# Attention and feed-forward in one program block: first output weights split beside the last two heads

## The edit

`attend` and `network` no longer have blocks of their own: `attend` returns one function for each engine, with a hook `beside` at the end of each step, and `network` runs them in its block. Its tensors lie at fixed places in memory that attention has finished with by then, and its PSUM banks are attention's. The loads start once the last keys are made. Pieces 0 to 3 get their high parts on ScalarE in steps 50, 52, 54 and 56; pieces 0 to 2 their low parts on VectorE in steps 54, 58 and 66, piece 3 on GpSimd in step 67. In step 67 (after the last head's last values) TensorE makes seven of the eight blocks of three w_o tiles; the eighth, which needs heads 6 and 7, follows once the last mix is there. The sampled row's part of the mix moves from the end of attention to its start, and of pieces 0 to 9 VectorE takes the low parts of 0, 1, 2, 4, 6, 9 in place of 0, 3, 6, 9.

```diff
-def attend(nc, g, keep, mixh):
-    with ExitStack() as ctx:
+def attend(nc, g, keep, mixh, ctx):
+    if True:
...
-        block = ctx.enter_context(nc.Block())
-
-        @block.gpsimd
-        def _(pool):
+        def on_pool(pool, beside):
             pool.tensor_copy(keep.k_lo[1][NOPE:QK, :], f32(keep.k_lo[0][NOPE:QK, :])).then_inc(ropes_p, 1)
+            pool.wait_ge(row_hi, 1)
+            pool.wait_ge(ropes_p, 1)
+            pool.tensor_tensor(mixh_lo[:, :, PQ:NT], keep.o_s[:, :, :], f32(mixh_hi[:, :, PQ:NT]), ALU.subtract).then_inc(row_lo, 1)
...
+                beside(pool, i)
...
+LOW_BY_DVE = [0, 1, 2, 4, 6] + list(range(9, 78, 3))
+EARLY_HIGH = (6 * PER_HEAD + 2, 6 * PER_HEAD + 4, 6 * PER_HEAD + 6, 7 * PER_HEAD)
+EARLY_LOW = (6 * PER_HEAD + 6, 7 * PER_HEAD + 2, len(UNITS) + 2)
+
+O_ORDER = (4, 5, 6, 7, 0, 1, 2, 3)
+O_EARLY = 3
...
         @block.sync
         def _(sp):
+            sp.wait_ge(left.keyed, 4 * GROUPS)
...
-                if n == 2:
-                    sp.dma_start(res[:, :, :], g["x_res"]).then_inc(res_in, 16)
+                if n == 3:
                     sp.dma_start(pe_raw[:, :, :], g["pe_t"]).then_inc(pe_in, 16)
                     sp.dma_start(taps[:, :, :], g["taps"]).then_inc(const_in, 16)
                     sp.dma_start(hist[:, :, :], g["conv_hist"]).then_inc(const_in, 16)
+                    sp.wait_ge(left.scored, 7 * PER_HEAD)
+                    sp.dma_start(res[:, :, :], g["x_res"]).then_inc(res_in, 16)
...
-            for n in range(3):
-                weight(n)
+            def beside(pool, i):
+                if i == len(UNITS) + LAG:
+                    pool.wait_ge(left.scored, len(UNITS))
+                    weight(3)
+                    pool.wait_ge(wlo_p, 1)
+
+            left.pool(pool, beside)
...
-            for n in range(3):
-                weight(n)
+            def beside(act, i):
+                if i in EARLY_HIGH:
+                    weight(EARLY_HIGH.index(i))
+
+            left.act(act, beside)
...
+            def beside(dve, i):
+                if i in EARLY_LOW:
+                    dve.wait_ge(left.scored, (6 * PER_HEAD, 7 * PER_HEAD, len(UNITS))[EARLY_LOW.index(i)])
+                    weight(EARLY_LOW.index(i))
...
+            def mixed_tile(n, ks):
+                hi, lo = tiles(w_hi, n), tiles(w_lo, n)
+                for k in ks:
+                    if n == 0 and k < 4:
+                        pe.wait_ge(left.mix_lo, 2 * k + 2)
+                        pe.wait_ge(left.row_lo, 1)
+                    mm = product(pe, out_bank("o", n)[:, 0:NT], (hi[:, k, :], lo[:, k, :]), mixes[k], k == O_ORDER[0], k == O_ORDER[-1])
+                if ks[-1] == O_ORDER[-1]:
+                    mm.then_inc(mixed, 1)
+
+            def beside(pe, i):
+                if i == len(UNITS) + LAG:
+                    for n in range(O_EARLY):
+                        wait_low(pe, n)
+                        wait_free(pe, "o", n)
+                        mixed_tile(n, O_ORDER[:-1])
+
+            left.pe(pe, beside)
             pe.wait_ge(blank, 1)
             for n in range(NW):
                 kind, i = STREAM[n]
+                if n < O_EARLY:
+                    mixed_tile(n, O_ORDER[-1:])
+                    if n == O_EARLY - 1:
+                        first_total(0)
+                    continue
                 wait_low(pe, n)
...
-                if kind == "o" and i == 1:
-                    first_total(0)
...
-            with nc.cleanup_on_exit():
-                attend(nc, g, keep, mixh)
-        with nc.cleanup_on_exit():
-            network(nc, g, keep, mixh)
+            with nc.cleanup_on_exit(), ExitStack() as last:
+                network(nc, g, keep, mixh, attend(nc, g, keep, mixh, last), base, last)
```

More of the change, by code:

```diff
@@ L75, in sem @@
         return self.nc.alloc_semaphore(name=f"{self.tag}_{name}")
+class Kept:
+    pass
 def f32(ap):
@@ L932, in attend @@
         scaled, mix_hi, mix_lo = sem("scaled"), sem("mix_hi"), sem("mix_lo")
-        row_hi = sem("row_hi")
+        row_hi, row_lo = sem("row_hi"), sem("row_lo")
         def slot(h):
@@ L990, in _, with on_act @@
                         .then_inc(mix_lo, 1)
[L991 to L998, removed]
+                beside(pool, i)
+        def on_act(act, beside):
             def keys(pr, c):
@@ L1012, in _ @@
             act.activation(ident_r[:, :], keep.ident[:, :], ACT.Copy).then_inc(ident_hi, 1)
+            act.activation(mixh_hi[:, :, PQ:NT], keep.o_s[:, :, :], ACT.Copy).then_inc(row_hi, 1)
             for kind, n in OPENING2:
@@ L1053, in _, with on_dve @@
                     act.activation(mixh_hi[rows, h // 2, 0:PQ], o[rows, :], ACT.Copy).then_inc(mix_hi, 1)
-            act.activation(mixh_hi[:, :, PQ:NT], keep.o_s[:, :, :], ACT.Copy).then_inc(row_hi, 1)
-        @block.vector
-        def _(dve):
+                beside(act, i)
+        def on_dve(dve, beside):
             dve.memset(f32(neg[:, :, :]), 0.0).then_inc(blank, 1)
@@ L1122, in _, with on_pe @@
                        .then_inc(scaled, 1)
-        @block.tensor
-        def _(pe):
+                beside(dve, i)
+        def on_pe(pe, beside):
             made = {"keys": 0, "turn": 0, "spread": 0}
@@ L1264, in _ @@
                     spread_inverse(done)
+                beside(pe, i)
+        left = Kept()
+        left.pool, left.act, left.dve, left.pe = on_pool, on_act, on_dve, on_pe
+        left.banks = ps_m + [ps_k[1]] + ps_s + [ps_o[0]]
+        left.ps_sum, left.ps_sq = ps_k[0], ps_o[1]
+        left.keyed, left.key_lo, left.reduced, left.scored, left.expd = keyed, key_lo, reduced, scored, expd
+        left.used, left.scaled, left.inverted, left.row_lo, left.mix_lo = used, scaled, inverted, row_lo, mix_lo
+        return left
 BIG = FT // 2 * P
@@ L1278 @@
 FIRST_TILE = {"o": 0, "e": KD, "g": 2 * KD, "up": 3 * KD, "down": 3 * KD + 2 * FT}
-def network(nc, g, keep, mixh):
-    with ExitStack() as ctx:
-        ar = Arena(nc, ctx, "ff")
[L1284 to L1290, removed]
+Q_AT, WK_AT, SLOT0_AT, SLOT1_AT, SLOT2_AT, C_AT, V_AT, REST_AT = 0, 16896, 25088, 41472, 57856, 74240, 107008, 173568
@@ new lines @@
+PIECE_F = 4 * BIG
+PLACES = {
+    "r": Q_AT, "w_lo2": Q_AT + 8960, "pe_hi": Q_AT + 14592,
+    "w_lo0": WK_AT, "ones": WK_AT + 5632, "tails": WK_AT + 6144, "rstd": WK_AT + 6848,
+    "w_lo1": SLOT0_AT, "res": SLOT0_AT + 5632,
+    "w_lo3": SLOT1_AT, "emb": SLOT1_AT + 5632,
+    "w_hi0": SLOT2_AT, "w_hi1": SLOT2_AT + PIECE_F, "w_hi2": SLOT2_AT + 2 * PIECE_F, "w_hi3": SLOT2_AT + 3 * PIECE_F,
+    "raw0": SLOT2_AT + 4 * PIECE_F, "raw1": SLOT2_AT + 5 * PIECE_F, "raw2": SLOT2_AT + 6 * PIECE_F, "raw3": SLOT2_AT + 7 * PIECE_F,
+    "pe_raw": C_AT + 28672, "taps": C_AT + 30912, "hist": C_AT + 31616, "gained": C_AT + 31968, "live": C_AT + 32320, "eps": C_AT + 32384,
+    "h_hi": V_AT, "h_lo": V_AT + 24640, "x_hi": V_AT + 49280, "pe_lo": V_AT + 58240, "seed": V_AT + 60480, "sig": V_AT + 63296,
+    "x_lo": REST_AT, "cv": REST_AT + 8960, "h": REST_AT + 13440}
@@ new lines, with network, sb @@
+LOW_BY_DVE = [0, 1, 2, 4, 6] + list(range(9, 78, 3))
[3 more added lines that the diff above has]
+O_EARLY = 3
+def network(nc, g, keep, mixh, left, base, ctx):
+    if True:
+        ar = Arena(nc, ctx, "ff")
+        sem = ar.sem
+        def sb(name, shape, dt=F32):
+            return nc.alloc_sbuf_tensor_at("ff_" + name, shape, dt, offset=base + PLACES[name])
+        raw = [sb(f"raw{i}", [P, BIG]) for i in range(RAWS_F)]
+        w_hi = [sb(f"w_hi{i}", [P, BIG], F32R) for i in range(RAWS_F)]
+        w_lo = [sb(f"w_lo{i}", [P, BIG], F32R) for i in range(RAWS_F)]
+        res, r, emb = (sb(name, [P, KD, NT]) for name in ("res", "r", "emb"))
+        x_hi, x_lo = sb("x_hi", [P, KD, NT], F32R), sb("x_lo", [P, KD, NT], F32R)
@@ L1291, in network @@
         pe_raw = sb("pe_raw", [P, 2, NT])
-        pe_hi, pe_lo = pair("pe", [P, 2, NT])
-        h_hi, h_lo = pair("h", [P, FT, NT])
+        pe_hi, pe_lo = sb("pe_hi", [P, 2, NT], F32R), sb("pe_lo", [P, 2, NT], F32R)
+        h_hi, h_lo = sb("h_hi", [P, FT, NT], F32R), sb("h_lo", [P, FT, NT], F32R)
         rstd = sb("rstd", [P, NT])
@@ L1304, in network @@
         mean_sq = sig[:, 0, :]
-        banks = [bank(f"b{i}") for i in range(BANKS_F)]
-        ps_sum, ps_sq = bank("sum"), bank("sq")
+        banks, ps_sum, ps_sq = left.banks, left.ps_sum, left.ps_sq
         mixes = [(t[:, k, :], l[:, k, :]) for t, l in (mixh, (keep.mixp_hi, keep.mixp_lo)) for k in range(4)]
@@ L1329, in by_dve @@
         def by_dve(n):
-            return n % 3 == 0
+            return n in LOW_BY_DVE
         def wait_low(eng, n):
+            done_d = sum(k <= n for k in LOW_BY_DVE)
             if by_dve(n):
-                eng.wait_ge(wlo_d, n // 3 + 1)
+                eng.wait_ge(wlo_d, done_d)
             else:
-                eng.wait_ge(wlo_p, n - n // 3)
+                eng.wait_ge(wlo_p, n + 1 - done_d)
         def wait_used(eng, n):
@@ L1351, in wait_free @@
```

(63 more changed lines are left out.)

## What the kernel has to compute

```python
def layer(x, pe, ...):
    z = x @ w_in
    q_a, c_raw, kr_raw, u = jnp.split(z, [...], axis=-1)
    ...
    o = prompt_attention(qf, k, kv[..., QK_NOPE:], pos)          # 8 heads x 64
    pool_out = pool_mix(u_ext, n_hist, pos0, w_pool, s_pool)     # 512 wide
    mix = jnp.concatenate([o.reshape(B, T, MLA_WIDTH), pool_out], axis=-1) @ w_o
    x1 = layer_norm(ALPHA * x + mix, ln1_g, ln1_b)
    ffn, new_conv = conv_ffn(x1, conv_hist, w_up, w_dw, b_dw, w_down)
    ple = jax.nn.sigmoid(x1 @ w_pg) * (pe @ w_pe)
    x2 = layer_norm(ALPHA * x1 + ffn + ple, ln2_g, ln2_b)
    return x2, c, kr, new_pool, new_conv
```

## Where the time went without the edit

| | before |
|---|---|
| time, median of 2 runs | 646.23 us (646.02 to 646.44) |
| the profiled execution's own time | 646.82 us |
| its span on the slowest core (core 2) | 645.2 us |
| spans of the 8 cores | 637.4 to 645.2 us |
| TensorE matmul busy | 550.0 us (85%) |
| VectorE, ScalarE, GpSimd busy | 63%, 51%, 51% |
| TensorE in slices 21 and 22 of 40 (323 to 355 us) | 6 and 3 tenths busy |
| its granted clock in the same slices | 8 and 5 tenths |
| DMA in slices 11 to 21 (161 to 339 us) | 0 tenths in each |

### Its profile

One profiled execution on the slowest core, in us unless ns is written; L12 is line 12 of the kernel. 1 busy time (PEld: TensorE's weight loads), 2 busy tenths in 40 slices (PEclk: granted clock), 3 DMA queues, 4 the chain that ended last, 5 costly groups with the idle time before them and its releaser, 6 DMA issues. The chain is left out here.

```text
span 645.2 us, 12715 instructions; the slowest of 8 cores (637.4 to 645.2 us)
## 1 busy us (share of the span) xinstructions
PE 550.0 (85%) x3911; PEld 517.8 (80%) x3911; DVE 406.6 (63%) x782; ACT 330.9 (51%) x640; POOL 329.5 (51%) x255
## 2 busy tenths in 40 slices
PE   2795686788799999999963986999999999999980
PEld 2695676788677888888843975999999999999980
DVE  3298287968466474757520889677787888742315
ACT  3442255354555766566642457466656656633303
POOL 3463253463100445353643678957666666865724
PEclk9999879688899899899985986999999999999995
DMA  5850632334000000000007642556555655655202
GB/s 158 251 177 7 124 96 82 111 95 150 6 0 2 2 1 2 2 2 2 2 2 234 211 135 67 140 193 192 168 161 169 182 167 200 190 188 174 84 0 71
DMA packets 23686, 67.72 MB, mean 105 GB/s; under 512 B 6715, under 2 KB 8596, under 8 KB 23494
## 3 DMA queue, kind: packets, MB, share of 16 engines
q1 hardware_dynamic: 23622, 66.93, 34.2%
HBM read 65.30 MB, written 1.61 MB: 104 GB/s over the span
## 5 line engine op out<-in xcount | busy, mean ns | idle before, releaser
L1420 POOL TENSOR_TENSOR ff_w_lo<-ff_raw,ff_w_hi 128x1024 fp32r<-128x1024 f32 (+1 forms) x52 | 137.0, 2640 | 48.1 <-ACT ff_w_hi L1491 48.0
L85 PE MATMUL ff_b<-ff_x_hi,ff_w_hi 128*128 128x280 f32 x416 | 123.1, 296 | 5.9 <-POOL ff_x_lo L1469 4.3
L87 PE MATMUL ff_b<-ff_x_lo,ff_w_hi 128*128 128x280 f32 x416 | 122.7, 295 | 0.0
L86 PE MATMUL ff_b<-ff_x_hi,ff_w_lo 128*128 128x280 f32 x416 | 122.6, 295 | 0.0
L982 POOL TENSOR_TENSOR at_p_lo<-at_p,at_p_hi 128x264 fp32r<-128x264 f32 x64 | 56.5, 890 | 89.2 <-ACT at_p_hi L1035 86.9
L1491 ACT ACTIVATE ff_w_hi<-ff_raw 128x1024 fp32r<-128x1024 f32 (+1 forms) x78 | 87.1, 1119 | 24.8 <-PE ff_b L87 22.8
L85 PEld LDWEIGHTS ff_b<-ff_x_hi,ff_w_hi 128*128 128x128 f32 x416 | 79.6, 191 | 6.9 <-issue 6.9
L85 PE MATMUL tk_b<-keys_keys,tk_ring_hi 128*128 128x288 f32 (+2 forms) x184 | 61.7, 335 | 26.7 <-DVE tk_c L586 12.5
L86 PEld LDWEIGHTS ff_b<-ff_x_hi,ff_w_lo 128*128 128x128 f32 x416 | 79.7, 192 | 0.0
L87 PEld LDWEIGHTS ff_b<-ff_x_lo,ff_w_hi 128*128 128x128 f32 x416 | 79.5, 191 | 0.0
L316 POOL TENSOR_TENSOR tk_ring_lo<-tk_raw,tk_ring_hi 128x1024 fp32r<-128x1024 f32 x19 | 45.7, 2411 | 36.0 <-ACT tk_ring_hi L360 36.0
(11 more groups left out here) (292 smaller groups left out, 1532.5 us busy)
## 6 DMA issues: line engine op xcount, KB each, us to landing
ff_raw<-in_w_up SPq DMA_DIRECT2D x44, 512.0 KB, 3.9
ff_raw<-in_w_down SPq DMA_DIRECT2D x16, 704.0 KB, 4.2
tk_raw<-in_x_all SPq DMA_DIRECT2D x16, 512.0 KB, 4.9
ff_raw<-in_w_o SPq DMA_DIRECT2D x8, 512.0 KB, 7.1
ff_raw<-in_w_pg SPq DMA_DIRECT2D x8, 512.0 KB, 3.9
tk_raw<-in_w_qu SPq DMA_DIRECT2D x6, 512.0 KB, 6.2
ff_res<-in_x_res SPq DMA_DIRECT2D x1, 1120.0 KB, 11.1
out_y<-ff_r SPq DMA_DIRECT2D x8, 140.0 KB, 1.8
```

Of the source, the lines that this page charges most:

```text
L85: pe.matmul(out, lh, rh, start=first, stop=False, skip_group_check=True)
L86: pe.matmul(out, ll, rh, start=False, stop=False, skip_group_check=True)
L87: return pe.matmul(out, lh, rl, start=False, stop=last, skip_group_check=True)
L1420: pool.tensor_tensor(w_lo[:, n % RAWS_F, 0:width(n)], raw[:, n % RAWS_F, 0:width(n)], f32(w_hi[:, n % RAWS_F, 0:width(n)]), ALU.subtract). ...
```

## Measured

The kernel now needs 0.62% less time.

| | before | after |
|---|---|---|
| median time | 647.63 us (40 executions) | 646.8 us (41 executions) |
| ratio after to before | | 0.9938, 95% interval 0.9918 to 0.9957 |
| spans of the 8 cores, profiled execution | 637.4 to 645.2 us | 634.9 to 647.2 us |

By the ratio the change gains 0.6%, about 4 us (0.0062 x 647.6), by the medians 0.8 us; 14.2 were forecast. The ratio leaves out 18 of the 42 executions of the changed kernel as slow (42 with the profiled one), but in 15 of these the time is set by a core of the long group described next, which the change itself makes, so the medians say more of what the change is worth.

The account below looks back on a forecast made before the run. The prediction took the kernel to be bound at the change by a gap behind attention and TensorE's slow restart. 646.2 - 15.7 (gap and restart) + 1.5 (splits) = 632.0 us, range 627.0 to 639.0.

Parts of the forecast that it names:

- The gap behind attention and TensorE's restart are taken away: Between attention's last product and w_o: early load, splits and 63 products ahead of the last mix gain 15.7 us.
- The splits in the last two heads cost 1.5 us: Last two heads of attention: four weight roundings on ScalarE and three subtractions on VectorE lose an estimated 1.5 us.
- Layer norm and feed-forward only shift: After w_o: layer norm and feed-forward should only move in time, with no term in the sum.
- The way in which it could end slower: TensorE, without its rest, gets half speed later: 250 products cost 25 us, giving 657 us; slower by over 2% 0.04.

## Review

### Why the prediction was wrong

The forecast was 632.0 us, 14.2 us below the kernel before, within 627 to 639; measured is a ratio of 0.9938, about 4 us, and 0.8 us by the medians. The main cause is the half clock behind the weight splits among attention's last units: 57 of 328 core spans lie near 645 us instead of 635, in 32 of 42 executions at least one of the eight cores was among them, and in 30 such a core set the time. With the splits moved behind attention, which also delays the loads from the fifth piece on, none of 36 cores was; of 64 cores of the changed kernel beside it on the same chip 15 were. The half clock is not the whole miss. The nine executions without such a core took 637.8 to 641.5 us, about 8 us less than before, and with the splits moved behind attention two executions took 636.6 and 637.0 us against a median of 645.4 for the kernel before on that chip, 8.6 us less. The other 6 us or so of the forecast are mainly the layer norm and the feed-forward, which were put at nothing and grew by 4.0 us, and attention, which even on a core that soon had its clock back grew by 1.5 us more than priced.

- *The gap behind attention and TensorE's restart are taken away: 15.7 us.* Right in mechanism and nearly in size. From the last values to the layer norm's first total, core 5 took 50.6 us before and 36.0 after, 14.6 us less. The early tiles run at once (the first 0.1 us behind attention's last product), and the mix comes later, as foreseen.
- *The splits in the last two heads cost 1.5 us.* This is the step that failed. Four roundings on ScalarE and three subtractions on VectorE were given one small estimate, with no term for what waits behind them. On core 5 attention grew from 123.3 to 126.3 us, 3.0 more; on core 4 it took 134.8, which is 11.5 above the same 123.3. A subtraction and a rounding stand directly ahead of short operations that TensorE needs between head 6 and head 7: the reciprocal came 2.7 us and the shift 2.2 us later. TensorE paused there for 1.14 to 1.16 us on every core, where it had no such pause before and has none with the splits behind attention. Its clock fell to 1.2 GHz during the pause or up to 1.2 us behind it, and on three of the eight cores of the profiled execution it stayed there for 27.3 us, through the rest of the last head, until the w_o tiles had begun; the spans put that at one core in six. It costs such a core 8.5 us in attention (134.8 against 126.3) and 1.7 us in w_o. Two things stay open. One is what of this is due to which split: with the third and fourth rounding alone, or the first subtraction alone, moved two steps later, pauses of 0.71 to 0.87 us and stretches of 27.3 us were left, and with all of these moved the clock fell later on one of the two cores that could be read and not at all on the other. The other is why a fall lasts 27.3 us on some cores and 3.4 on others.
- *The time is that of one core.* The sum followed one core's path, and the metric takes the slowest of eight. A loss of 10 us that meets a core with a chance of one in six meets at least one of eight in 1 - 0.826^8 = 78% of the executions, if the cores are independent; it was 32 of 42, 76%. On core 5, which did not have it, the change is worth 7.6 us by the stages (436.0 to 428.4).
- *Layer norm and feed-forward only shift.* This step failed too: a term of 4.0 us, put at nothing. From the layer norm's first total to the end core 5 took 262.1 us before and 266.1 after. Of the 2.1 us that the layer norm grew by, 1.28 are a table load (ACT_TABLE_LOAD) on ScalarE, here in the timeline of core 5 after the change and then where it stood before:

```profile
372.72 1.28 ACT L1555 ACT_TABLE_LOAD   x1 [0.84 <-DVE ff_rstd L1656]
```

```profile
344.76 1.28 ACT L1491 ACT_TABLE_LOAD   x1 [6.86 <-DMA ff_raw<-in_w_o]
```

  Before, it was the first thing ScalarE did in the block of the feed-forward, in time that the first weight load left it, and the layer norm's square root needed no load. In the merged block it stands directly ahead of that square root, and VectorE's reciprocal waits. The Trainium skill, page "ScalarE activation tables: per-element evaluation and per-set limits", section "Table sets in the compiler and the runtime", says that the back end places table loads per block; the trace agrees: one block less, and the load has moved, with seven loads on core 5 in either kernel. Most of the rest is in the layer norm's four total matmuls, which now run at a granted clock of 0.50: 2.20 us from the first start to the last end instead of 1.30. The last 1.9 us, from the first gate product to the end, I have not followed.
- *The way in which it could end slower* was half clock later on, because TensorE no longer rests behind attention, at a cost of 25 us. Half clock did cost the time, but it came ahead of the place that was meant, behind a pause of TensorE and not for want of one.

### What to carry to other kernels

A long operation put on an engine "with room" costs what waits behind it in that engine's order: look for the short operations there that the bottleneck engine needs, and put the long one behind them, or behind the loop. A pause of 1.14 us on TensorE, and the lower clock behind it, went here with 3.0 us more of attention on one core and 11.5 on another. With eight cores and the slowest as the metric, look at the spans of all of them over many executions: a rare loss on one core is a common loss of the program. When two blocks are merged, see where the table loads went.

### What the runs showed of the hardware

TensorE stayed at 1.2 GHz for 20.6 us in which it was busy for 20.28, and came back to 2.4 GHz 3.7 us after the first of the w_o products (342.97 to 346.7 us), on core 4. Cores 6 and 7 got it back as long after theirs (3.6 and 3.7 us), but cores 0, 1 and 5 after 3.4 us, while the last head's products still ran. The Trainium skill, page "TensorE: Matmul & The Clock Gate", Part 1, has the throttled clock as the default state and activity as what releases it; the trace agrees in that the clock came back while TensorE worked, but on core 4 being busy for 20.28 of 20.6 us did not bring it back, where on core 5 the same products ran at 1.00 from 321.65 us on.

On the two chips on which the changed kernel was varied a granted clock of 0.81, between the two levels, stood for over 100 us in all on pairs of cores: on 0 and 1 alone with only ScalarE's third and fourth rounding moved, on 2 and 3 alone with the changed kernel as it is. Cores 1, 2 and 3 of the latter:

```profile
400.00:500.00 100.00, 99.16 (x765) 98.96 (x764) 82.48 (x172) 59.58 (x120) 66.80 (x36) 1.00 0.58 172
...
400.00:500.00 100.00, 100.00 (x699) 100.00 (x698) 75.12 (x155) 55.04 (x108) 60.06 (x33) 0.81 0.51 155
...
400.00:500.00 100.00, 100.00 (x699) 100.00 (x698) 72.35 (x156) 55.02 (x108) 57.58 (x33) 0.81 0.53 156
```

In the same 100 us cores 2 and 3 record 699 matmuls, core 1 records 765. The Trainium skill, page "TensorE: Matmul & The Clock Gate", Part 1, tells of a limiter that takes a whole die to 13/16; here the clock is that, 0.81, but it came by pairs, with another pair of the same die at full clock (core 1 above).
